# A hybrid decoder layer: chunk solve with the inverse and its transpose side by side, split output and query projections, and block-wise waits in the down projections

## The diff under test

**1. Chunk solve.** T and its transpose U are kept side by side. U starts as an identity (laid by ScalarE) whose first level VectorE fills above the diagonal from MT. Each level is X, then P = T X into one part of a PSUM bank and its transpose (X^T U) into another part of the same bank; VectorE fills T from the first under `below` and U from the second under `above` (the last level makes only the transpose, since only U is read after it). The transpositions by TensorE and ScalarE's copies of U go. The pieces between the steps have a new order (`behind`), in which D, E and R are split between engines (D and E of GpSimd, DX and EX of ScalarE; RP of GpSimd ahead of R of TensorE), and some waits follow the new order. The sample states are loaded in eight transfers over rounds 2 to 5. The mask `above` is loaded on GpSimd's queue in stage 1.

**2. Output and query projections.** Both use halves and three fp32r matmuls. GpSimd splits the eight w_out tiles (the first four as soon as `mix_ss` is there and they have landed, the others as their memory comes free) and the four w_xq tiles. ScalarE copies the rounded high halves of the mixed outputs and of the normed x, VectorE subtracts to get the low halves. ScalarE now waits for `mix_g` 6 before it empties the memory keys. w_xq is loaded into w_out's first four tiles as those are done with; the six vc tiles and first four w_ff1 tiles are loaded behind the kc and w_xo tiles. 43 semaphores are cleared ahead of the loads of heads64 and spread6, 32 behind them before.

**3. Down projections.** `down` waits per block, at the first tile of each loop, for the hidden tiles up to that block, in place of one wait for all at the start.

```diff
-        plan = [("C", 0), ("D", 0), ("G", 0), ("D", 1), ("T", 0), ("G", 1), ("T", 1), ("C", 1)]
+        plan = [("C", 0), ("D", 0), ("DX", 0), ("G", 0), ("D", 1), ("DX", 1), ("T", 0), ("G", 1), ("T", 1), ("C", 1), ("E", 0), ("EX", 0)]
...
-            plan += [("U", c, 0) for c in here]
-            fill = {(1, 0): [("D", n0)], (1, 1): [("R", s0)], (1, 2): [("G", n0)],
-                    (2, 0): [("V", s0), ("K", c0)], (2, 1): [("T", n0), ("D", n1)], (2, 2): [("O", s0)],
-                    (3, 0): [("G", n1), ("E", c0)], (3, 1): [("R", s1), ("M1", c0)], (3, 2): [("M2", c0)],
-                    (4, 0): [("V", s1), ("K", c1)], (4, 1): [("T", n1), ("M3", c0)], (4, 2): [("O", s1), ("E", c1)],
-                    (5, 0): [("M1", c1)], (5, 1): [("M2", c1)], (5, 2): [("M3", c1)]}
+            behind = {(1, "X"): [("D", n0), ("M1", c0)], (1, "P"): [("DX", n0), ("R", s0), ("G", n0)],
+                      (2, "X"): [("M2", c0), ("RP", s1), ("E", c1)], (2, "P"): [("V", s0), ("EX", c1), ("T", n0)],
+                      (3, "X"): [("K", c0), ("D", n1)], (3, "P"): [("O", s0), ("DX", n1), ("M3", c0)],
+                      (4, "X"): [("R", s1)], (4, "P"): [("G", n1), ("M1", c1), ("M2", c1)],
+                      (5, "X"): [("V", s1), ("E", n0), ("RP", c0)], (5, "P"): [("T", n1), ("EX", n0), ("K", c1), ("O", s1), ("M3", c1)]}
...
 # TensorE
                 def P_(c, k):
                     v = c % 2
                     pe.wait_ge(sem(f"x{v}"), ev(c, k))
-                    triple(ps[v], U[c % 4], X[v]).then_inc(sem(f"Pp{v}"), 1)
+                    if k == 1:
+                        pe.wait_ge(sem(f"ui{v}"), c // 2 + 1)
+                    if k < levels(c):
+                        triple(ps[v], U[c % 4], X[v])
+                    triple(ps[v][:, 192:384], X[v], U[c % 4]).then_inc(sem(f"Pp{v}"), 1)
 # ScalarE
+                def T_piece(c):
+                    if c >= 4:
+                        act.wait_ge(sem("Vp"), c - 3)
+                    act.activation(U[c % 4], eye.unsqueeze(1).to_broadcast([P, NP, CW]), ACT.Copy).then_inc(sem("ueye"), 1)
 # VectorE
+                    dve.wait_ge(sem("ueye"), c + 1)
+                    fill(U[c % 4], above, 0, MT[c % 4]).then_inc(sem(f"ui{c % 2}"), 1)
...
-                    fill(c, k, ps[v]).then_inc(sem(f"pd{v}"), 1)
+                    if k < levels(c):
+                        fill(T_[c % 4], below, k, full(ps[v]))
+                    fill(U[c % 4], above, k, full(ps[v][:, 192:384])).then_inc(sem(f"pd{v}"), 1)
...
 # GpSimd, stage 3
-                pool.wait_ge(sem("mk_out"), 2)
...
+                def halves(i, hi, lo, raw):
+                    pool.tensor_tensor(hi, raw, ones[:, 0:1].to_broadcast([P, KT * P]), ALU.mult).then_inc(sem("wo_hi"), 1)
+                    pool.wait_ge(sem("wo_hi"), i + 1)
+                    pool.tensor_tensor(lo, raw, hi, ALU.subtract).then_inc(sem("wo_lo"), 1)
+                pool.wait_ge(sem("mix_ss"), 1)
+                for n in range(KT):
+                    if n == 4:
+                        pool.wait_ge(sem("mk_out"), 2)
+                        pool.dma_start(o["mkT"], mkT).then_inc(sem("mem_out"), 16)
+                        pool.wait_ge(sem("mv_ps"), 2)
+                    if n == 7:
+                        pool.wait_ge(sem("mv_out"), 2)
+                        pool.dma_start(o["mv"], mv).then_inc(sem("mem_out"), 16)
+                        pool.wait_ge(sem("mix_bc"), 6 * NB)
+                    pool.wait_ge(sem(f"wo{n}"), 16)
+                    halves(n, wo_hi[n], wo_lo[n], w_o[n])
+                for n in range(XH):
+                    pool.wait_ge(sem(f"wq{n}"), 16)
+                    halves(KT + n, wo_hi[n], wo_lo[n], w_q[n])
 # TensorE
+                def three(bank, w, k, x_hi, x_lo, first, last):
+                    hi, lo = (a[:, k * P:(k + 1) * P] for a in w)
+                    pe.matmul(bank[:, 0:BW], hi, x_hi, start=first, stop=False)
+                    pe.matmul(bank[:, 0:BW], hi, x_lo, start=False, stop=False)
+                    return pe.matmul(bank[:, 0:BW], lo, x_hi, start=False, stop=last)
 # ScalarE
+                for k in range(2):
+                    act.activation(mixed_hi[6 + k], mixed[6 + k], ACT.Copy).then_inc(sem("mix_hi"), 1)
+                act.wait_ge(sem("mix_g"), 6)
                 for h in range(2):
                     act.wait_ge(sem("mk_ps"), h + 1)
...
+                mixed_high(0)
 # VectorE
+                dve.wait_ge(sem("mix_hi"), 2)
+                for k in range(6, KT):
+                    dve.tensor_tensor(mixed_lo[k], mixed[k], mixed_hi[k], ALU.subtract).then_inc(sem("mix_lo"), 1)
                 dve.wait_ge(sem("mix_g"), 6)
...
                         dve.tensor_tensor(x_, x_, (ps[7], ps[3], ps[4])[i % 3][:, 0:BW], ALU.mult).then_inc(sem("mix_done"), 1)
+                        if j and b < 2:
+                            mixed_low(b, j - 1)
...
-                def down(n, k4):
+                def down(g, n, k4):
                     pe.wait_ge(sem("w_lo"), n - (N_F - 1))
                     for b in range(NB):
+                        if k4 == 0:
+                            pe.wait_ge(sem("hid_lo"), g * 24 + (22 + b))
...
-                        pe.wait_ge(sem("hid_lo"), g * 24 + 24)
```

More of the change, by code:

```diff
@@ L1140, in build @@
             here = [c for c in (c0, c1) if c <= NSEQ]
[L1141 to L1146 removed]
+            behind = {(1, "X"): [("D", n0), ("M1", c0)], (1, "P"): [("DX", n0), ("R", s0), ("G", n0)],
[3 more added lines that the diff above has]
+                      (5, "X"): [("V", s1), ("E", n0), ("RP", c0)], (5, "P"): [("T", n1), ("EX", n0), ("K", c1), ("O", s1), ("M3", c1)]}
             for k in range(1, L + 1):
[L1148 removed]
+                for name in "XP":
                     plan += [(name, c, k) for c in here if k <= levels(c)]
[L1150 to L1151 removed]
+                    for f, c in behind[k, name]:
+                        if 0 <= c <= NSEQ and not (f in ("R", "RP", "V", "O", "M3") and c == NSEQ):
                             plan.append((f, c))
@@ L1543, in G_, with fill @@
                     dve.tensor_tensor(aT[c % 6][:, :, 0:w], g[:, :, 0:w], Dm[c % 2][:, :, 0:w], ALU.mult).then_inc(sem("mt"), 1)
-                def fill(c, k, bank):
-                    mask = below[:, k, :].bitcast(mybir.dt.uint32).unsqueeze(1).to_broadcast([P, NP, CW])
-                    return dve.copy_predicated(T_[c % 4], mask, full(bank))
+                def fill(dst, masks, k, src):
+                    mask = masks[:, k, :].bitcast(mybir.dt.uint32).unsqueeze(1).to_broadcast([P, NP, CW])
+                    return dve.copy_predicated(dst, mask, src)
                 def T_piece(c):
@@ L1671, in build @@
         w_o = ring4 + [zml[:, 3 + k, 0:KT * P] for k in range(3)] + [w_last]
-        w_q = [qkv[:, 3 + n, 0:KT * P] for n in range(XH)]
+        w_q = ring4
         w_x = [qkv[:, 3 + n // 2, (n % 2) * 512:(n % 2) * 512 + 512] for n in range(KT)]
@@ L1688, in build @@
         h_hi, h_lo = feat_r[:, 0:KT, :], regH_r[:, :, :]
+        more_r = rounded("more", [P, MORE])
+        mixed_hi = [feat_r[:, 23 + k, :] for k in range(3)] + [feat_r[:, 11 + k, :] for k in range(3)] + [rows_r[:, k, :] for k in range(2)]
+        mixed_lo = [feat_r[:, 14 + k, :] for k in range(3)] + [feat_r[:, 2 + k, :] for k in range(3)] + [feat_r[:, k, :] for k in range(2)]
+        wo_hi = [feat_r[:, 17 + k, 0:KT * P] for k in range(4)] + [feat_r[:, 8 + k, 0:KT * P] for k in range(3)] + [more_r[:, 0:KT * P]]
+        wo_lo = [regW_r[:, k * KT * P:(k + 1) * KT * P] for k in range(3)] + [ext_r[:, 0:KT * P]] + \
+                [feat_r[:, 5 + k, 0:KT * P] for k in range(3)] + [more_r[:, 1152:1152 + KT * P]]
+        ORDER = (6, 7, 0, 1, 2, 3, 4, 5)
         hid_hi, hid_lo, hid = feat_r[:, KT:2 * KT, :], feat_r[:, 2 * KT:3 * KT, :], feat[:, 2 * KT:3 * KT, :]
@@ L1761, in _ @@
                 q.dma_start(qkv[:, 6, 0:1024], t["w_xo2"][3]).then_inc(sem("wx3"), 16)
+                for b in range(6):
+                    q.dma_start(vc[b], t["cv"][:, b, :]).then_inc(sem(f"vc{b}"), 16)
+                for k in range(4):
+                    q.dma_start(ring4[k], t["w_ff1"][k]).then_inc(sem(f"r{k}"), 16)
                 def load(n, k, name, idx):
@@ L2101, in _ @@
                             norm_root(0, b - 1)
+                        if b and n >= 4:
+                            x_high(b - 1, 2 * (n - 4))
+                            x_high(b - 1, 2 * (n - 4) + 1)
                 for b in range(NB):
@@ L2106, in _ @@
                             norm_root(0, 2)
+                        if b == 0 and n >= 2:
+                            for k in range(4 * (n - 2), 4 * (n - 2) + 4):
+                                x_high(2, k)
                 def exps(i):
@@ L2276, in _ @@
                             add_square(0, b, n - 1)
+                        if b == 0 and n < 6:
+                            mixed_low(2, n)
                         if b and n == 4:
```

(5 more changed lines are left out.)

155 lines of the change are left out of this document (87 added, 68 removed).

## The program it belongs to

```python
# gated delta rule, in chunks of c = 64 tokens (per head, for all chunks)
m_low = where(strict, kb @ k.T * decay, 0)
rhs   = concat([v * beta, kb * exp(G)])
sol   = triangular_solve(m_low + eye(c), rhs, lower, unit_diagonal)
...
# the layer, after the mixers
mix = concatenate([dn_out, ml_out, s5_out])
x = x + mix @ w_out
x = x + cross_attn(rmsnorm(x, norm_x), mem_k, mem_v, w_xq, w_xo)
hf = rmsnorm(x, norm_ff) @ w_ff1
x = x + square(relu(hf)) @ w_ff2
```

## The kernel as it stood

| | |
|---|---|
| median of 3 runs | 1855.9 us (1851.82 to 1860.81) |
| profiled execution | 1855.58 us, its span 1853.8 us, mean granted TensorE clock 0.972 |
| TensorE (PE) busy | 95% of the span |
| VectorE, ScalarE, GpSimd busy | 35%, 28%, 22% |
| DMA | 54 GB/s over the span |

### Profiler output for the unedited kernel

The page is one execution under the profiler, slowest core; times in us unless marked ns, Lnnn a source line. Parts: engine busy times, 40 slices in busy tenths (PEclk is TensorE's granted clock), DMA queues, the critical chain, the costliest instruction groups (busy, mean ns, idle before and its releaser), DMA issues.

```text
span 1853.8 us, 35766 instructions
## 1 busy us (share of the span) xinstructions
PE 1765.5 (95%) x15260; PEld 1555.2 (84%) x15260; DVE 653.2 (35%) x1282; ACT 523.9 (28%) x1177; POOL 415.0 (22%) x278
## 2 busy tenths in 40 slices
PE   6999989999999998999999999999999999999997
PEld 4666679998888986566666879999999999999997
DVE  7656566531444436324233361111111111111244
ACT  3443644311444432011133243101310132013211
POOL 1010213331212110000100013333433333333520
PEclk9999999998999998999999799999999999999999
DMA  4110111112232117400130001111111111111202
GB/s 138 52 36 23 31 37 46 36 55 51 38 77 38 23 35 288 172 0 1 68 136 1 1 24 44 37 46 47 46 45 46 45 45 45 45 46 46 80 16 78
DMA packets 52338, 100.28 MB, mean 54 GB/s; under 512 B 7744, under 2 KB 34736, under 8 KB 51952
## 3 DMA queue, kind: packets, MB, share of 16 engines
q1 hardware_dynamic: 51168, 96.25, 16.5%
q0 software_dynamic: 1040, 2.12, 0.4%
HBM read 90.18 MB, written 7.58 MB: 53 GB/s over the span
## 4 chain that ended last, share of the span: by engine, by line
PE 56%; DVE 2%; POOL 2%; ACT 1%; issue 0%; POOLq 0%; DVEq 0%; ACTq 0%
PE ps L2000 13%; PE ps L2001 13%; PE ps L2002 13%; PE ps L1878 12%; PE ps L1983 1%; PE ps L1848 1%; PE ps L1912 1%; PE ps L1841 1%; PE ps L1857 1%; POOL feat_r L1822 1%; PE ps L1924 0%; PE ps L1936 0%; POOL regH_r L1824 0%; PE ps L1831 0%; DVE feat L2307 0%
## 5 line engine op out<-in xcount | busy, mean ns | idle before, releaser
L2000 PE MATMUL ps<-feat_r,rows_r 128*128 128x352 f32 x1392 | 453.2, 326 | 9.9 <-DVE feat_r L2365 8.1
L2002 PE MATMUL ps<-feat_r,regW_r 128*128 128x352 f32 x1080 | 348.4, 323 | 0.0
L2000 PEld LDWEIGHTS ps<-feat_r,rows_r 128*128 128x128 f32 x1392 | 263.2, 189 | 11.6 <-issue 9.0
L2001 PE MATMUL ps<-regH_r,rows_r 128*128 128x352 f32 x768 | 247.0, 322 | 0.0
L2002 PEld LDWEIGHTS ps<-feat_r,regW_r 128*128 128x128 f32 x1080 | 204.4, 189 | 0.0
L2001 PE MATMUL ps<-feat_r,rows_r 128*128 128x352 f32 x624 | 202.0, 324 | 0.0
L2173 ACT ACTIVATE feat<-ps 128x352 f32<-128x352 f32 x96 | 44.5, 464 | 488.4 <-PE ps L2002 488.4
L443 PE MATMUL ps<-regH,regW 128*128 128x352 f32 x528 | 162.6, 464 | 1.4 <-DVE regH L853 1.4
L2365 DVE TENSOR_TENSOR feat_r<-feat,feat_r (+1 forms) x96 | 53.1, 554 | 309.0 <-ACT feat_r L2177 309.0
L443 PEld LDWEIGHTS ps<-regH,regW 128*128 128x128 f32 x528 | 99.6, 192 | 56.4 <-issue 4.2
L2001 PEld LDWEIGHTS ps<-regH_r,rows_r 128*128 128x128 f32 x768 | 144.9, 189 | 0.4 <-issue 0.2
(11 more groups left out here) (439 smaller groups left out, 2972.3 us busy)
## 6 DMA issues: line engine op xcount, KB each, us to landing
regW<-w_ff_in SPq DMA_DIRECT2D x45, 512.0 KB, 3.4
regW<-w_in_in SPq DMA_DIRECT2D x27, 512.0 KB, 3.5
regA<-xT_in SPq DMA_DIRECT2D x6, 1408.0 KB, 14.4
ext<-w_ff_in SPq DMA_DIRECT2D x15, 512.0 KB, 3.5
regA<-scr SPq DMA_DIRECT2D x48, 96.0 KB, 3.6
yT_out<-regA SPq DMA_DIRECT2D x12, 352.0 KB
feat<-cv_in SPq DMA_DIRECT2D x8, 512.0 KB, 14.7
regH<-ck_in SPq DMA_DIRECT2D x8, 512.0 KB, 6.9
```

What stands on the lines that cost most here:

```text
L2000: pe.matmul(bank[:, 0:BW], hi, rhs_hi(k, b), start=(k == 0), stop=False)
L2001: pe.matmul(bank[:, 0:BW], hi, rhs_lo(k, b), start=False, stop=False)
L2002: ins = pe.matmul(bank[:, 0:BW], lo, rhs_hi(k, b), start=False, stop=(k == KT - 1))
```

## Expected

TensorE, busy 95% of the span, was taken as the bound. Chunk solve -29, projections -32.8, front +20, later turns +3 and +3, down projections -11.6 sum to -47.4 from 1855.6: 1808 us, range 1780 to 1830.

## Measured

Faster: a run takes 3.0% less time than it did.

The changed kernel takes 1800.9 us (median of 4 runs, 1799.6 to 1803.7) beside 1858.4 for the kernel before in the same runs: a ratio of 0.970, interval 0.967 to 0.973. The profiled execution took 1799.6 us, its span 1797.8. The forecast of 1808 was 7 us high, within its range.

The account below looks back on a forecast made before the run.

Parts of the forecast that it names:

- Every hop has cover: Chunk solve: other matmuls, 0.35 us or more behind X and 0.70 behind P, hide each step through ScalarE or VectorE.
- EX ahead of the third X copy: Chunk rounds, ScalarE: the second chunk's three exponentials and the identity copy delay the third X copy by about 0.55 us.
- waits that no engine explains: Eight chunk rounds: 4 us of the difference left in place, as rounds averaged 27.6 us against 26.8 undisturbed.
- nothing, or a gain: Chunk rounds: eight state loads instead of two on SP cost nothing, or gain something inside the 4 us left in place.
- Rival (b): Chunk solve: VectorE's queue sets the pace, only 12.6 us gained, and the front is at +25: 1824 us; chance 0.20.
- The term of 32.8: Output and query projections: 288 f32 matmuls at 0.594 us become three passes at 0.160 each, -32.8 us.
- about seven turns of 2.15, +15: Front: VectorE's three clamps and six gatings alternate with GpSimd's eight weight-split operations, ending about 15 us later.
- The bounds, 2.5 and 25: Front, forecast +20 us: +2.5 if only the subtractions delay, +25 with all turns and the value projection at half clock.
- Rival (a): Front: VectorE and GpSimd don't hold each other up; +2.5 us there, nothing later: 1785 us; chance 0.20.
- Later turns: GpSimd's splits against VectorE after the front: +3 us at the norm after the first query tile, +3 in attention.
- Rival (c): Down projections: another wait for the same moment ends as late, so part 3 gives nothing: 1820 us; chance 0.08.
- (d): Rounds 1 to 8: sparser rounds keep the clock at 1.2 GHz, +23 us each, three giving 1877 us; chance 0.04.

## Review

### Why the prediction was right or wrong

**Part 1** was right in its mechanism, and for the eight rounds in size: they lost 27.4 us, and the sum had 27.5 for them (189 and the 4 left in place, against 220.5). "Every hop has cover" held: the eighth round shows TensorE busy for all of its 21.84 us, and in the kernel with the transfers moved a full round, the seventh, for all of 23.18, near the 23.7 of the sum (22.9 of matmuls). The late place that I named, EX ahead of the third X copy, does not show as a wait. The rounds are not alike, though: the first and the last were shorter than reckoned by 1.1 and 1.9, and rounds 3 to 5 longer by 2.0 to 2.3 each. The 4 us that I left for "waits that no engine explains" hold these, so that term stood for something, but nothing in the working said what. I named the split state loads as "nothing, or a gain": the stalls come with them and move with them. The 2.8 us by which the whole stretch missed lie in the ninth round, where the sum had -1.4 and the trace +1.7 at a lower clock. With this chunk code that round took 33.5 to 38.3 us in eleven profiles, at granted clocks from 0.85 to 0.69, and the 35.5 of before lies inside, so what the change does there is not shown. Rival (b), VectorE as the bound, falls: 15 of 24 us busy.

**Part 2, the products**: 288 products in 142.0 us instead of 173.0. The term of 32.8 holds to within 2: here a pass takes 0.162 (740 records in 120 us, 770 to 890), not the 0.160 of the earlier trace rows, and 864 passes of that size come to 140. The estimate by the four passes of the Trainium skill ("FP8 and Floating Point Precision", TensorE Precision Notes), 42.8, does not hold.

**Part 2, the front** is the step that failed: "they take turns, each waiting for the other's whole operation", applied as "about seven turns of 2.15, +15" to clamps and gatings. No turn was taken at the gatings. The rows that I had read, L946 in the earlier trace rows, are steps that each wait for the one before; the gatings wait for nothing. That difference decides: with waits put between them they did take turns, 16.54 us. The rows bore less than I read from them, too: of the three steps two took 1.34 and only the last, beside GpSimd, 2.85, so "5.61 against 3 x 1.24" is one collision and not a row of turns. I also priced the two new subtractions at 1.24 each, alone, and it was they that collided, at 5.77. So the front grew by 10.7, not 20, from another place in VectorE's queue, and part of it, 3.8 us, as the lower clock that I had put at 2. The bounds, 2.5 and 25, held it, but that is luck: the cost that I forecast did not occur, and a collision that I had put at nothing, at the subtractions, came in its place. Rival (a) had the gatings right and the rest wrong.

**Later turns.** In attention the split of MLP weights met one multiplication, as forecast, and attention grew by 1.8 us where the sum had 3. In the ten profiles that share this code attention took 81.3 to 84.3 against 79.6 before, so the term is 1.7 to 4.7. The wait for the norm after the first query tile, also 3, does not appear: among the waits from 753 to 910 us stand only two of attention's own, 3.3 and 0.6.

**Part 3** was right in mechanism and size, -11.6 against 11.5 in the trace and 11.4 to 15.0 when undone. Of the 11.5, 8.1 are the waits; the clock behind them gave back about 5, more than the 3.5 of the sum (half clock for 3.4 and 6.8 us in the kernel before), and the stretch lost some 1.7 elsewhere. Rival (c), another wait in the same place, falls; so does (d), since the granted clock was 1.00 in every one of the eight rounds after the first (0.93).

Against the five stretches the sum was 9.3 too dear in the front, 2.3 in projections and attention, and 2.8 too good in the rounds: 8.6 or so of 56.0. The nearness of the sum owes something to that: the front's error and the ninth round's have opposite signs.

### What to carry to other kernels

When two engines share a way to memory, a number of turns is not enough to price it: find out also whether the contending instructions wait between each other. Here six operations without a wait kept the other engine out to their end in every run where it worked beside them, and in the one run with waits they took turns; but two subtractions took turns without a wait, so the rule is not complete. Price each new instruction on the critical queue at its stretched length if the other engine works then, and put what the next engine waits for ahead of what only comes later. A long wait of TensorE can cost a second time, at the lower clock behind it, and a short one as well: behind a wait of 2.4 the memory values still took 8.74. Four moves (the two subtractions, GpSimd's start, two reciprocals, the held MLP splits) were worth 14 us here, measured together; the front's three alone were not told from the changed kernel by the whole time (0.969 and 0.970).

### What was not expected of the hardware

Six back-to-back operations of VectorE with two SBUF tensors each kept GpSimd's one operation standing for 9.72 us, and did so with tensor-tensor products as well (8.91); with a wait between them both engines alternated (16.54 us for the six). The two subtractions in the changed kernel, though, took turns without a wait between them, after the first had itself come in while GpSimd was at work (2.9 us each); why they did and the gatings did not is left open. Nor do turns explain this: beside the reciprocals that stand ahead of the two subtractions GpSimd's operations already took 2.91 and 3.24 instead of 1.89 and 2.41, and 2.34 and 1.89 in the kernel that has the subtractions elsewhere. The clamp, with one tensor in SBUF as its input, was held up too, 1.95 instead of 0.33 us.

TensorE's stalls in the middle of a piece, up to 1.8 us, follow transfers on SyncE's queue by some 6 us and move with them. The trace's records of the DMA show one more thing in front of them. A queue that the page names "instruction" moves 102 packets of 16 KB in the span. Each of the six stalls of over half a microsecond in the eight rounds ends 1.3 to 1.5 us after such a packet has ended (508.59 and 510.12, 534.89 and 536.32, 561.26 and 562.71), and each of these packets had started 5.0 to 5.7 us after the one before it, where most follow within 4.6; behind the four other gaps of that size the stall is 0.3 us or none. So the trace points at TensorE waiting for its own code, fetched late while transfers run. That is read off the order of events and from one experiment that moved the transfers; no run changed the fetching, so the cause is argued and not shown.
